# Low-rank projection and head norms on 32-wide blocks, and another order of matmuls in mixer and cross-attention

### What does this kernel compute?

```python
x = x + 0.5 * swiglu_ffn(x, ...)                     # 1024 -> 2816 -> 1024
h = rmsnorm(x); pin = h @ w_in                       # rg_x | rg_y | q | k | v | g | a_low (16 columns)
hs, h_last = rglru(causal_dwconv(xb), ...)           # 512 wide, 8 heads
rg_out = rmsnorm(hs * gelu(yb))
z = a_low @ gla_w_a2 + gla_b_a2                      # low-rank forget gate, rank 16 -> 256
o, S = gla_chunked(q, k, v, log_sigmoid(z) / 16, S0) # 4 heads, dk 64, dv 128
gla_out = rmsnorm(o) * silu(g)                       # norm over the 128 values of each head
x = x + concat([rg_out, gla_out]) @ w_out
x = x + cross_attend(rmsnorm(x), mem_k, mem_v)       # 4 heads of 256, 256 memory tokens
x = x + 0.5 * swiglu_ffn(x, ...)
y = rmsnorm(x)
```

### What does the change do?

The low-rank product becomes 16 fp32 matmuls: its weights are padded with zeros to 32 columns, and each of four column blocks (32 PSUM partitions) sums two of the eight 128-row slices; the second product (`decay_logits`) then adds the four blocks through `w_a2`, which is loaded four times into 128 rows. The head norm's statistics become one matmul per head, with 32 columns of ones, all tokens at once, into the head's own 32-partition block; square root and reciprocal then work on 128 partitions by all tokens, and the spread is one matmul per head, with 32 rows of weights (`sel`) by all tokens. Some calls of TensorE are reordered: in the mixer `norm_stats("rgo")` and `norm_spread("rgo")` each go behind a tile, in the last block the statistics of the cross-attention norm go behind `out_pair` and its spread behind a further tile; in cross-attention of blocks 0 and 1 `scores(n, 2)` goes ahead of the first transposition of probabilities, and the first output tile waits for the second half of the heads only before its fifth slice. The output tiles of these two blocks are written out where a loop stood. No line of the diff touches the feed-forward function itself.

```diff
@@ -270,6 +270,7 @@
         st, o = at("st", [P, 2, 2, 12], o)
+        sel, o = at("sel", [P, 8], o)
         o = (o + 63) // 64 * 64
@@ -356,12 +357,11 @@
-        al, _ = at("al", [RANK, NMAX], o)
+        al, _ = at("al", [P, NMAX], o)
         gg, o = at("gg", [P, 4, NMAX], o)
         vt, o = at("vt", [P, TT, 4 * P], o)
-        w_al_hi, o = at("w_al_hi", [P, KT, RANK], o, F32R)
-        w_al_lo, o = at("w_al_lo", [P, KT, RANK], o, F32R)
-        w_a2, o = at("w_a2", [RANK, 2 * P], o)
+        w_al, o = at("w_al", [P, KT, 32], o)
+        w_a2, o = at("w_a2", [P, 2 * P], o)
         hcar, o = at("hcar", [P, 4, 1], o)
@@ -420,13 +420,14 @@
         scaled, normed = sem("scaled"), sem("normed")
+        sel_done = sem("sel_done")
...
-        lam_done, wal_done = sem("lam_done"), sem("wal_done")
+        lam_done, pads_done = sem("lam_done"), sem("pads_done")
@@ -629,9 +630,11 @@
                     sp.dma_start(bd[:, :, :], a["gates"]).then_inc(mix_in, 16)
-                    sp.dma_start(w_a2[:, :], a["w_a2"]).then_inc(mix_in, 16)
+                    sp.wait_ge(pads_done, 1)
+                    for g in range(4):
+                        sp.dma_start(w_a2[32 * g:32 * g + RANK, :], a["w_a2"]).then_inc(mix_in, 16)
                     sp.dma_start(h0[:, :, :], a["h0"]).then_inc(mix_in, 16)
-                    sp.dma_start(R[:, 0, 0:KT * RANK], a["w_alow"]).then_inc(mix_in, 16)
+                    sp.dma_start(w_al[:, :, 0:RANK], a["w_alow"].rearrange("p (k r) -> p k r", k=KT)).then_inc(mix_in, 16)
                     sp.dma_start(taps_s[:, :, :, :], a["conv0"]).then_inc(state_in, 16)
@@ -795,6 +798,11 @@
                     act.wait_ge(scaled, p.index - 1)
+                if kind == "glo":
+                    ins = nc.scalar.activation(sq[:, 3, 0:p.N], bank("st", kind, n)[:, 0:p.N], ACT.Sqrt, bias=vec[:, V_EPS:V_EPS + 1],
+                                               scale=1.0 / P)
+                    release(ins, "st", kind, n)
+                    return
                 ins = nc.scalar.activation(st[:, p.index % 2, 0, 0:m], bank("st", kind, n)[:, 0:m], ACT.Sqrt, bias=vec[:, V_EPS:V_EPS + 1],
@@ -898,17 +906,12 @@
             nc.scalar.activation(rgc[:, 1, :], rgc[:, 0, :], ACT.Exp, scale=-1.0).then_inc(lam_done, 1)
-            act.wait_ge(mix_in, 16 * 5)
-            nc.scalar.activation(w_al_hi[:, :, :], R[:, 0, 0:KT * RANK].rearrange("p (k r) -> p k r", k=KT), ACT.Copy).then_inc(wal_done, 1)
-
             act.wait_ge(lam_done, 2)
...
                 N = NS[n]
-                if n == 0:
-                    act.wait_ge(wal_done, 2)
                 for j in range(8):
@@ -1107,6 +1110,9 @@
                     full_wait(dve, "rb", k2, n2, NORMS[k2, n2].groups - 1)
+                if kind == "glo":
+                    nc.vector.reciprocal(sq[:, 3, 0:p.N], sq[:, 3, 0:p.N]).then_inc(scaled, 1)
+                    return
                 nc.vector.reciprocal(st[:, p.index % 2, 1, 0:m], st[:, p.index % 2, 0, 0:m]).then_inc(scaled, 1)
@@ -1422,7 +1428,7 @@
                 full_wait(dve, "low", n)
-                ins = nc.vector.tensor_copy(al[:, 0:N], bank("low", n)[0:RANK, 0:N])
+                ins = nc.vector.tensor_copy(al[:, 0:N], bank("low", n)[:, 0:N])
                 release(ins, "low", n)
@@ -1493,16 +1499,18 @@
+            dve.wait_ge(const_in, 32)
+            nc.vector.tensor_reduce(sel[:, 0:1], ident[:, 0:P:32], AX.X, ALU.add).then_inc(sel_done, 1)
             dve.wait_ge(down_done, DOWNS)
+            nc.vector.memset(w_al[:, :, :], 0.0)
+            nc.vector.memset(w_a2[:, :], 0.0).then_inc(pads_done, 1)
             nc.vector.memset(S[:, 0, :, :], 0.0)
...
                 evict("rg", 0, j)
-            dve.wait_ge(wal_done, 1)
-            nc.vector.tensor_tensor(w_al_lo[:, :, :], R[:, 0, 0:KT * RANK].rearrange("p (k r) -> p k r", k=KT),
-                                    w_al_hi[:, :, :].bitcast(F32), ALU.subtract).then_inc(wal_done, 1)
+            dve.wait_ge(mix_in, 16 * 8)
             rg_conv(0)
@@ -1726,6 +1734,11 @@
                         pe.wait_ge(squared, p.sq0 + q + 1)
+                    if kind == "glo":
+                        for g in range(HEADS):
+                            ins = nc.tensor.matmul(dst[32 * g:32 * g + 32, 0:p.N], ones[:, 0:32], sq[:, g, 0:p.N], start=True, stop=True)
+                        ins.then_inc(sq_used, 1)
+                        continue
                     for g in range(p.groups):
@@ -1737,6 +1750,15 @@
                 pe.wait_ge(scaled, p.index + 1)
+                if kind == "glo":
+                    if n == 0:
+                        pe.wait_ge(sel_done, 1)
+                    for g in range(HEADS):
+                        rows = slice(32 * g, 32 * g + 32)
+                        fill_wait(pe, "rb", kind, n, g)
+                        filled(nc.tensor.matmul(bank("rb", kind, n, g)[:, 0:p.N], sel[rows, 0:1].to_broadcast([32, P]),
+                                                sq[rows, 3, 0:p.N], start=True, stop=True), "rb", kind, n, g)
+                    return
                 for g in range(p.groups):
@@ -1814,7 +1836,7 @@
-            def tile(t, k4, group, hi, lo, N, norm_of=None):
+            def tile(t, k4, group, hi, lo, N, norm_of=None, half_of=None):
@@ -1826,6 +1848,9 @@
                         pe.wait_ge(normed, NORMS[norm_of].out0 + k // 4 + 1)
+                    if half_of is not None and k == 4:
+                        for i in range(TT):
+                            read_wait(pe, "pv", half_of, i, 1)
                     c = slice(k * P, k * P + P)
@@ -1861,6 +1886,8 @@
                 N = NS[n]
+                if n == 0:
+                    pe.wait_ge(mix_in, 16 * 8)
                 pe.wait_ge(conv_done, n + 1)
@@ -1868,12 +1895,13 @@
                 N = NS[n]
-                if n == 0:
-                    pe.wait_ge(wal_done, 2)
                 fill_wait(pe, "low", n)
-                for k in range(KT):
-                    ins = split_mm(bank("low", n)[0:RANK, 0:N], w_al_hi[:, k, :], w_al_lo[:, k, :], xh[n][:, k, 0:N], xl[n][:, k, 0:N],
-                                   k == 0, k == KT - 1)
+                for kk in range(2):
+                    for part in (xh[n], xl[n]):
+                        first, last = kk == 0 and part is xh[n], kk == 1 and part is xl[n]
+                        for g in range(4):
+                            ins = nc.tensor.matmul(bank("low", n)[32 * g:32 * g + 32, 0:N], w_al[:, 4 * kk + g, :],
+                                                   part[:, 4 * kk + g, 0:N].bitcast(F32), start=first, stop=last, skip_group_check=True)
                 filled(ins, "low", n)
@@ -1961,9 +1989,9 @@
-            def one(kind, n, j, hi, lo, N, norm_of=None):
+            def one(kind, n, j, hi, lo, N, norm_of=None, half_of=None):
                 t = FIRST[kind, n] + j
-                tile(t, t % RING, t // RING, hi, lo, N, norm_of)
+                tile(t, t % RING, t // RING, hi, lo, N, norm_of, half_of)
@@ -2021,15 +2049,15 @@
                 gla_kv(n, 1)
+                next_tile(0)
                 norm_stats("rgo", n)
-                next_tile(0)
                 gla_scores(n, 2)
...
                     gla_kv(n, 2)
+                    next_tile(2)
                     norm_spread("rgo", n)
-                    next_tile(2)
                     gla_out(n, 2)
@@ -2056,13 +2084,15 @@
                         token_tiles(FIRST["memv", 0] + 4 * half, xm_hi, xm_lo, MEM, banks=2 * half, behind=4 * half)
+                    out_pair(n)
                     norm_stats("xan", 0, (0,))
-                    out_pair(n)
                     one("out", n, 2, mo_hi, mo_lo, NS[n])
...
                     norm_stats("xan", 0, (1,))
+                    one("out", n, 4, mo_hi, mo_lo, NS[n])
                     norm_spread("xan", 0)
-                    tiles(FIRST["out", n] + 4, 1, mo_hi, mo_lo, NS[n])
+                    for j in range(5, 8):
+                        one("out", n, j, mo_hi, mo_lo, NS[n])
@@ -2162,8 +2192,8 @@
                     scores(n, 1)
+                    scores(n, 2)
                     probs_transpose(n, 0)
-                    scores(n, 2)
                     probs_transpose(n, 1)
@@ -2174,7 +2204,8 @@
                                 read_wait(pe, "sc", n, t, q)
-                            read_wait(pe, "pv", n, t, q)
+                            if q == 0:
+                                read_wait(pe, "pv", n, t, q)
                 else:
@@ -2206,7 +2237,13 @@
                         read_wait(pe, "ot", 2, q)
-                tiles(FIRST["co", n], 2, mo_hi, mo_lo, NS[n])
+                    read_wait(pe, "pv", 2, 1, 1)
+                if n < 2:
+                    one("co", n, 0, mo_hi, mo_lo, NS[n], half_of=n)
+                    for j in range(1, 8):
+                        one("co", n, j, mo_hi, mo_lo, NS[n])
+                else:
+                    tiles(FIRST["co", n], 2, mo_hi, mo_lo, NS[n])
...
```

### What does the profiler show before the change?

One profiled execution on the slowest core, in us unless ns is written; L12 is line 12 of the kernel. 1 busy time (PEld: TensorE's weight loads), 2 busy tenths in 40 slices (PEclk: granted clock), 3 DMA queues, 4 the chain that ended last, 5 costly groups with the idle time before them and its releaser, 6 DMA issues. The chain is left out here.

```text
span 2429.3 us, 36690 instructions
## 1 busy us (share of the span) xinstructions
PE 2380.0 (98%) x15020; PEld 2323.5 (96%) x15020; DVE 1071.6 (44%) x1728; ACT 487.1 (20%) x686; POOL 472.0 (19%) x205
## 2 busy tenths in 40 slices
PE   7999999999999999999999999999999999999998
PEld 7999999999999989899898999889999999999998
DVE  6444434344443663454633424345433443433345
ACT  4222221212220241411310202222111111111111
POOL 2444434434440000000000000012211121221111
PEclk9999999999999999999988999999999999999998
DMA  4554444445441554556557384931110101111112
GB/s 155 208 208 178 169 179 190 160 160 207 167 169 73 206 188 160 204 212 224 215 209 282 132 299 180 344 130 36 52 52 35 52 35 52 35 52 44 43 35 74
DMA packets 88481, 352.42 MB, mean 145 GB/s; under 512 B 7872, under 2 KB 15440, under 8 KB 78160
## 3 DMA queue, kind: packets, MB, share of 16 engines
q1 hardware_dynamic: 88112, 351.07, 39.4%
q10 hardware_dynamic: 288, 0.18, 0.0%
HBM read 280.49 MB, written 70.72 MB: 145 GB/s over the span
## 5 line engine op out<-in xcount | busy, mean ns | idle before, releaser
L1710 PE MATMUL ps<-a_hi,w_sb 128*128 128x384 f32 (+1 forms) x2112 | 691.4, 327 | 6.6 <-DVE a_lo L1200 4.6
L1712 PE MATMUL ps<-a_hi,w_sb 128*128 128x384 f32 (+1 forms) x2112 | 689.8, 327 | 0.0
L1711 PE MATMUL ps<-a_lo,w_sb 128*128 128x384 f32 (+1 forms) x2112 | 689.7, 327 | 0.0
L690 POOL TENSOR_TENSOR w_sb<-w_raw,w_sb 128x1024 fp32r<-128x1024 f32 x132 | 318.1, 2419 | 1508.8 <-ACT w_sb L752 1508.8
L1710 PEld LDWEIGHTS ps<-a_hi,w_sb 128*128 128x128 f32 x2112 | 397.6, 188 | 8.3 <-issue 3.6
L1711 PEld LDWEIGHTS ps<-a_lo,w_sb 128*128 128x128 f32 x2112 | 397.7, 188 | 0.0
L1712 PEld LDWEIGHTS ps<-a_hi,w_sb 128*128 128x128 f32 x2112 | 397.6, 188 | 0.0
L1283 DVE SCALAR_TENSOR_TENSOR x<-ps,x 128x384 f32<-128x384 f32 (+1 forms) x528 | 279.3, 534 | 199.5 <-PE ps L1712 199.4
L1269 DVE TENSOR_TENSOR hf<-sil,ps 128x384 f32<-128x384 f32 x132 | 70.3, 533 | 644.7 <-ACT sil L824 644.7
L1710 PE MATMUL ps<-h_hi,w_sb 128*128 128x384 f32 (+1 forms) x1056 | 344.7, 326 | 0.0
L1712 PE MATMUL ps<-h_hi,w_sb 128*128 128x384 f32 (+1 forms) x1056 | 344.2, 326 | 0.0
(11 more groups left out here) (258 smaller groups left out, 2662.8 us busy)
## 6 DMA issues: line engine op xcount, KB each, us to landing
w_sb<-split SPq DMA_DIRECT2D x148, 1024.0 KB, 5.2
split<-st_w SPq DMA_DIRECT2D x60, 1024.0 KB, 4.1
st_raw<-in_mix_tiles SPq DMA_DIRECT2D x60, 512.0 KB, 5.8
w_raw<-in_ffn_gate SPq DMA_DIRECT2D x44, 512.0 KB, 3.5
w_raw<-in_ffn_up SPq DMA_DIRECT2D x44, 512.0 KB, 4.3
w_raw<-in_ffn_down SPq DMA_DIRECT2D x44, 512.0 KB, 4.3
kc<-in_cache_k SPq DMA_DIRECT2D x5, 1024.0 KB, 7.4
kc<-in_cache_v SPq DMA_DIRECT2D x4, 1024.0 KB, 9.2
```

The source lines that it names most:

```text
L690: nc.gpsimd.tensor_tensor(w_lo_sb[:, slot_, :], raw[:, slot_, :], w_hi_sb[:, slot_, :].bitcast(F32), ALU.subtract)\
L1710: nc.tensor.matmul(dst, w_h, x_h, start=start, stop=False)
L1711: nc.tensor.matmul(dst, w_h, x_l, start=False, stop=False)
L1712: return nc.tensor.matmul(dst, w_l, x_h, start=False, stop=stop)
```

### How fast was the old version?

| | |
|---|---|
| median of 3 runs | 2428.7 us (2426.57 to 2429.86) |
| profiled execution, its own time | 2431.13 us |
| span of its profile | 2429.3 us |
| TensorE busy (PE) | 2380.0 us, 98% |
| VectorE, ScalarE, GpSimd busy | 1071.6, 487.1, 472.0 us |
| granted TensorE clock, mean | 0.989 of full speed |
| DMA over the span | 145 GB/s |

### What did the forecast say?

The prediction took TensorE, busy for 2380.0 of 2429.3 us, to bound the kernel. Savings of 4 + 11 - 2 + 7 = 20 us, discounted slightly for new waits, gave 2410 us, with 2402 to 2420.

### What happened to the run time?

New time over old: 0.9856, so faster.

The kernel after takes 2391.72 us (2391.24 to 2394.25 in 4 runs), the kernel before 2427.64 us (2422.86 to 2429.86); the ratio is 0.9856, with a 95% interval from 0.9842 to 0.9869. That is 36 us less, where the forecast was 19.

What follows compares the result with a forecast made beforehand.

Steps and rivals of the forecast that it cites:

- Low-rank product on column blocks: Low-rank product in the mixer blocks: 16 column-block matmuls take 3.0 us instead of 4.45, saving 4 us in all.
- The estimate of 0.185 us for a matmul: Low-rank product: one column-block matmul on 384 columns, scaled from the sample attention's 0.12 us on 256 columns.
- Head norm on blocks: Head norm statistics and spread: four side-by-side matmuls each, about 0.8 us each, saving 11 us in three blocks.
- The deduction: Between head norm statistics and spread: reciprocal on 384 instead of 12 elements, hidden by only one tile, costs 2 us of waits.
- Order of the mixer: Group and cross-attention norms behind tiles: hidden waits, with a little from the cross-attention output, save 7 us.
- Third scores ahead of the first transposition: Cross-attention: moving the third scores ahead brings nothing, since the second transposition still waits for the same VectorE work.
- the wait at the first output tile: Cross-attention output: splitting this wait saves a little, counted within the 7 us for order.
- The rival that such blocks do not overlap: Low-rank product and head norm: no overlap adds 22 us, head norm wins nothing, about 2444 us; slower given 0.04.
- the sum: Whole kernel: 4 + 11 - 2 + 7 = 20 us saved on TensorE, discounted slightly for new waits.

### Why the gain was twice the forecast

The main cause: about 24 of the 39.7 us between the two profiled executions are instructions and waits, close to the 20 us that the prediction summed; the other 15 us are TensorE's clock. The granted clock, summed over 1 us windows up to the last large matmuls, lost 20.5 us before and 5.1 us after. Over all executions the mean clock was 0.988 to 0.992 before and 0.994 to 0.996 after, so by an estimate from the middle of these (half a per cent of 2400 us) about 12 of the 36 us between the medians are clock. The prediction left the clock out, although the page of the kernel before showed two slices at 8 tenths, and its mean of 0.989 stood in the profile's table.

- Low-rank product on column blocks (priced at 4 us): the product went from 4.45 to 2.7 us in the first block, about 5 us in three; this is read from the traces, and no run put it back alone. The estimate of 0.185 us for a matmul, from the sample attention's column blocks, was a little high; it is 0.163 us, a quarter of the 0.656 us of a full-width fp32 matmul on 384 tokens in the same kernel (the prediction's 0.75 us was read from a duration and not from the starts). The Trainium skill, in "TensorEngine Tiling (Array Packing)", section "Theoretical Speedup", gives up to four times for a dimension of at most 32; this trace agrees, at 4.0.
- Head norm on blocks (priced at 11 us less 2 for the longer reciprocal): with the old head norm put back the kernel took 2402.3 us, 9 us more by the ratios, and 11.2 us more by the profiled spans. The matmuls were sized rightly (0.79 and 0.85 us for statistics and spread, priced at 0.8 each). The deduction was wrong: the reciprocal takes 2.55 us on 384 columns, but the one tile between statistics and spread hides it: behind it no matmul of the spread waits in any block, and one weight load waits 0.3 us, in the last block.
- Order of the mixer (priced at 7 us): put back alone, the group norm's order cost 5 us and the cross-attention norm's 4 to 5 us; the new order alone in the kernel before gained 13 us. The waits in it were read rightly (6.6 us of the 13.4 by which the profiled spans differ); the other 6.8 us were the clock.
- Third scores ahead of the first transposition (priced at nothing): nearly so. In the first two blocks of cross-attention the waits for probabilities are 1.63 us a block after and 1.40 us before; each of these blocks still gained about 1.4 us, mostly by the wait at the first output tile (1.1 us), which the prediction counted as a little within its 7 us. No run put this part back alone.
- The rival that such blocks do not overlap, as the way to 2444 us: they do overlap (0.163 us a matmul, not 0.656), so it did not come.
- The step that failed is the sum, which took every microsecond of TensorE as one at full clock. In the last mixer block of the kernel before TensorE ran at a mean granted clock of 0.91 from 1150 to 1330 us; this block alone gained 21.3 us, of which the clock's loss makes 13.7. The terms that the sum did hold were about 6 us too small together, by the low-rank product, the deduction for the reciprocal and cross-attention: as measured they add up to about 5, 11, 7 and 3 us, 26 us in all, which alone would have given about 2403 us. What is left of the 39.7 us, about 14 us, is the clock's.

That this loss costs time, and is not only a record, was shown by adding work to the kernel after: 24 fp32 matmuls of one column in each of eight places, against 30 wide matmuls that take as long at full clock. The narrow ones made the kernel 30.8 us slower than the wide ones (2465.7 against 2434.9 us), where the granted clock shows 34.2 us more lost. At that rate the 15.4 us are worth about 14 us. The Trainium skill, in "TensorE: Matmul & The Clock Gate", section "What's actually happening", says that a gate lets only part of the clock's pulses through, set by how busy the array has been lately. The traces agree on the two levels, with windows at 1.00 and at 0.50, that is 2.4 and 1.2 GHz. The same page of the Trainium skill, in its section "HAM oscillation — how this bites in real kernels", describes a kernel whose clock fell by waits for DMA. Here the clock fell without such a wait: at the end of a stretch of matmuls of one column, in which TensorE showed as busy for 5.00 of 5.00 us, and behind it.

What stays open is which part of the change removed which fall. Putting one part back raised the clock's loss in the mixer by 1.7 us (the head norm, or the group norm's order) or 3.4 us (the cross-attention norm's order), not by the 5 to 7 us that stood at those places before, while the order alone took away 6.8 of 20.5 us. The same 12 narrow matmuls of the head norm were followed by half clock in all three blocks of the kernel before, and with only the head norm put back in the last block alone. The loss in cross-attention moved between 1.7 and 3.4 us in the kernels that put one part back, although none of them changed anything there, so a difference of 1.7 us can be chance; each loss is read from one execution. Whether a fall comes hangs, then, on more than the instruction ahead of it; that it goes with the sum of narrow matmuls and waits, and with their places in time, is likely and not shown.

### What carries over to other kernels?

Read the granted clock by stage before summing up a change to a kernel that TensorE bounds: where it is under 1 for a stretch, its loss is time, although TensorE shows as busy. Narrow matmuls can cost the work behind them as well as their own time (here 30.8 us over eight places), and short waits may, so a change that takes several of them out of one stage should get a wider range upwards, with the stage's clock loss as its measure (15.4 us in the last mixer block here). Check a new vector operation against the tile that hides it before deducting it: here 2.55 us on VectorE cost TensorE 0.3 us at most.

### What did the runs show of the hardware?

- A reciprocal on 128x384 took 2.55 us on VectorE, a copy of the same shape 0.56 us; on 128x3 a reciprocal took 0.18 us.
- Half clock behind a busy stretch: 24 fp32 matmuls of one column, with no idle time on TensorE, were followed by 6 us at 0.50; behind 30 wide matmuls of the same length it stayed at 1.00.
- At half clock the wide fp32r matmuls on 384 columns started 0.32 us apart, at full clock 0.17 us.
- Executions of the kernel before differ by their clock: 18 of them run from 2425.2 us at a mean clock of 0.992 to 2432.7 us at 0.988, and the lower the clock, the longer the time; four of the kernel after lay within about 3 us, at 0.994 to 0.996.
